# Second attention of a fused two-block kernel: another place for unit 0's scores, and another order of scores, values, maxima and copies

### What is the reference?

```python
def mla_attention(q_nope, q_rope, k_nope, k_rope, v, q_chunk_blocks, k_chunk):
    scale = (MLA_NOPE + MLA_ROPE) ** -0.5
    def block(args):
        qn, qr, qc = args
        mask = k_chunk[None, :] <= qc[:, None]
        s = (jnp.einsum('bqhd,bkhd->bhqk', qn, k_nope)
             + jnp.einsum('bqhr,bkr->bhqk', qr, k_rope)).astype(jnp.float32) * scale
        p = jax.nn.softmax(jnp.where(mask, s, -jnp.inf), axis=-1)
        return jnp.einsum('bhqk,bkhd->bqhd', p.astype(v.dtype), v)
    ...
```

### Which lines change?

Unit 0's scores take all of bank 3 (512 columns), and their last 16 columns go to the start of bank 4, behind which the scores of units 2 to 4 follow; unit 1 has bank 2 for itself. The order of scores is unit 0's 512 columns, unit 1, unit 0's last 16, and later units 2 to 4. The values of units 0 and 1 wait for the next head's unit 0 exponential alone and run before the next head's scores of units 2 to 4. VectorE copies outputs 0 and 1 before the maxima of units 2 to 4. ScalarE's exponential of unit 0 waits for the maximum of unit 0 alone. For the first head, the scores, maxima, scaling and exponentials are put in the same order.

```diff
 UNIT_COLS = (528, 400, 272, 144, 128)
-HEAD_KEYS = 512 - UNIT_COLS[1]
+BANK = 512
+TAIL_KEYS = UNIT_COLS[0] - BANK
@@ scores_b
-            at_ = (3 * 512 - HEAD_KEYS, 2 * 512, 4 * 512, 4 * 512 + 272, 4 * 512 + 416)[idx]
+            rest = 4 * BANK + TAIL_KEYS
+            at_ = (3 * BANK, 2 * BANK, rest, rest + UNIT_COLS[2], rest + UNIT_COLS[2] + UNIT_COLS[3])[idx]
@@ TensorE
-            def scores_of_b(h, idx):
+            def scores_of_b(h, idx, part=0):
...
-                if idx == 0:
+                nk = META + P * t
+                if idx == 0 and part == 0:
...
-                wait(pe, exp_done_b, 5 * (h - 1) + group_end(idx))
-                if idx == 0:
+                    wait(pe, exp_done_b, 5 * (h - 1) + 1)
                     wait(pe, o_taken_b, 5 * (h - 2) + 2)
-                s = scores_b(idx) if t else ps[:, 4, UNIT_COLS[2] + UNIT_COLS[3]:UNIT_COLS[2] + UNIT_COLS[3] + META]
-                for k0, k1 in ((HEAD_KEYS, META + P * t), (0, HEAD_KEYS)) if idx == 0 else ((0, META + P * t),):
-                    if idx == 0 and k0 == 0:
-                        wait(pe, o_taken_b, 5 * (h - 1))
-                    last = nc.tensor.matmul(s[:, k0:k1], q_b[rows, h % 4, q0:q0 + P], k_b[rows, h % 4, k0:k1],
-                                            start=True, stop=True)
-                last.then_inc(s_done_b, 1)
+                elif idx == 0:
+                    wait(pe, exp_done_b, 5 * h)
+                elif idx == 1:
+                    wait(pe, exp_done_b, 5 * (h - 1) + 2)
+                    wait(pe, o_taken_b, 5 * (h - 1))
+                elif idx == 2:
+                    pe.wait_ge(exp_done_b, 5 * h + 1)
+                rest = TAIL_KEYS + UNIT_COLS[2] + UNIT_COLS[3]
+                s = scores_b(idx) if t else ps[:, 4, rest:rest + META]
+                k0, k1 = ((0, BANK), (BANK, nk))[part] if idx == 0 else (0, nk)
+                last = nc.tensor.matmul(s[:, k0:k1], q_b[rows, h % 4, q0:q0 + P], k_b[rows, h % 4, k0:k1],
+                                        start=True, stop=True)
+                if idx or part:
+                    last.then_inc(s_done_b, 1)
+
+            def first_scores_of_b(h):
+
+                scores_of_b(h, 0), scores_of_b(h, 1), scores_of_b(h, 0, part=1)
@@ values_of_b
-                    pe.wait_ge(exp_done_b, 5 * (h + 1) + 2)
+                    pe.wait_ge(exp_done_b, 5 * (h + 1) + (2 if units[0] else 1))
@@ head_b, TensorE
                 if more:
-                    scores_of_b(h + 1, 0), scores_of_b(h + 1, 1)
+                    first_scores_of_b(h + 1)
...
+                for idx in range(2, 5):
+                    transposes_b(h, idx)
+                values_of_b(h, 0, 1).then_inc(pv_done_b, 2)
                 if more:
                     for idx in range(2, 5):
                         scores_of_b(h + 1, idx)
-                for idx in range(2, 5):
-                    transposes_b(h, idx)
-                values_of_b(h, 0, 1).then_inc(pv_done_b, 2)
@@ before the first head, TensorE
-            for idx in range(5):
+            first_scores_of_b(0)
+            piece_b(("q", 1))
+            for idx in range(2, 5):
                 scores_of_b(0, idx)
-            piece_b(("q", 1))
@@ head_b, VectorE
                     scale_b(h + 1, (0, 1))
+                take_output_b(h, 0), take_output_b(h, 1)
+                if more:
                     for idx in range(2, 5):
                         maximum_b(h + 1, idx)
-                take_output_b(h, 0), take_output_b(h, 1)
@@ before the first head, VectorE
-            for idx in range(5):
+            maximum_b(0, 0), maximum_b(0, 1)
+            scale_b(0, (0, 1))
+            for idx in range(2, 5):
                 maximum_b(0, idx)
-            scale_b(0, (0, 1))
@@ exps_b, ScalarE
-                act.wait_ge(max_done_b, 5 * h + group_end(idx))
+                act.wait_ge(max_done_b, 5 * h + (group_end(idx) if idx else 1))
@@ before the first head, ScalarE
+            exps_b(0, 0), exps_b(0, 1)
             hi_part(J_P + 2)
-            exps_b(0, 0), exps_b(0, 1)
```

### Where does the old version spend its time?

The page is one execution under the profiler, slowest core; times in us unless marked ns, Lnnn a source line. Parts: engine busy times, 40 slices in busy tenths (PEclk is TensorE's granted clock), DMA queues, the critical chain, the costliest instruction groups (busy, mean ns, idle before and its releaser), DMA issues.

```text
span 2022.1 us, 37421 instructions
## 1 busy us (share of the span) xinstructions
PE 2005.7 (99%) x13376; PEld 1805.3 (89%) x13376; DVE 1319.0 (65%) x2199; ACT 851.0 (42%) x1499; POOL 1165.4 (58%) x1395
## 2 busy tenths in 40 slices
PE   9999999999999999999999999999999999999998
PEld 9999899999999988899999998777788888988987
DVE  7777757857646868757857678765512457857654
ACT  5454433433423577634433425344432234433433
POOL 6454356666757522156676767744455556666764
PEclk9999999999999999999999999999999999999999
DMA  5222122232223211022232323322223222232322
GB/s 190 82 76 77 59 84 92 76 125 83 97 93 124 85 43 43 23 89 94 80 126 87 106 93 105 106 83 84 77 91 103 84 84 95 83 125 84 125 83 84
DMA packets 51986, 183.06 MB, mean 91 GB/s; under 512 B 5648, under 2 KB 7824, under 8 KB 51856
## 3 DMA queue, kind: packets, MB, share of 16 engines
q1 hardware_dynamic: 50304, 178.87, 26.6%
q10 hardware_dynamic: 1552, 2.42, 0.4%
HBM read 179.17 MB, written 2.10 MB: 90 GB/s over the span
## 4 chain that ended last, share of the span: by engine, by line
PE 95%; DVE 3%; ACT 1%; issue 1%; DMA 0%; POOL 0%; SPq 0%; DVEq 0%; ACTq 0%
PE ps L805 25%; PE ps L806 25%; PE ps L807 24%; PE ps L929 4%; PE ps L930 4%; PE ps L931 4%; PE ps L1180 2%; PE ps L1197 2%; PE ps L1090 1%; PE ps L1121 1%; PE ps L1190 1%; DVE small L1839 1%; PE ps L877 1%; DMA w_raw<-stream 0%; PE ps L1105 0%
## 5 line engine op out<-in xcount | busy, mean ns | idle before, releaser
L739 POOL TENSOR_TENSOR w_lo<-w_raw,w_hi 128x256 fp32r<-128x256 f32 x1140 | 963.5, 878 | 740.4 <-ACT w_hi L2256 730.1
L805 PE MATMUL ps<-x_hi,w_hi 128*128 128x264 f32 (+2 forms) x2504 | 822.9, 329 | 0.3 <-POOL w_lo L770 0.3
L806 PE MATMUL ps<-x_lo,w_hi 128*128 128x264 f32 (+2 forms) x2504 | 813.5, 325 | 0.0
L807 PE MATMUL ps<-x_hi,w_lo 128*128 128x264 f32 (+2 forms) x2504 | 812.3, 324 | 0.0
L805 PEld LDWEIGHTS ps<-x_hi,w_hi 128*128 128x128 f32 x2504 | 471.3, 188 | 50.2 <-issue 5.4
L806 PEld LDWEIGHTS ps<-x_lo,w_hi 128*128 128x128 f32 x2504 | 470.8, 188 | 42.1 <-issue 0.2
L807 PEld LDWEIGHTS ps<-x_hi,w_lo 128*128 128x128 f32 x2504 | 471.3, 188 | 39.6
L2256 ACT ACTIVATE w_hi<-w_raw 128x1024 fp32r<-128x1024 f32 x267 | 278.1, 1049 | 72.3 <-PE ps L807 56.6
L805 PE MATMUL ps<-g_hi,w_hi 128*128 128x264 f32 (+3 forms) x648 | 208.0, 321 | 1.8 <-DVE g_lo L1916 1.0
L806 PE MATMUL ps<-g_lo,w_hi 128*128 128x264 f32 (+3 forms) x648 | 205.9, 318 | 0.0
L807 PE MATMUL ps<-g_hi,w_lo 128*128 128x264 f32 (+3 forms) x648 | 205.7, 317 | 0.0
(11 more groups left out here) (278 smaller groups left out, 3049.4 us busy)
## 6 DMA issues: line engine op xcount, KB each, us to landing
w_raw<-stream SPq DMA_DIRECT2D x334, 512.0 KB, 3.4
h<-x_t SPq DMA_DIRECT2D x4, 528.0 KB, 6.9
out_t<-h SPq DMA_DIRECT2D x6, 256.0 KB, 2.3
scratch<-rotary_tables ACTq DMA_DIRECT2D x4, 264.0 KB, 5.3
out_t<-h ACTq DMA_DIRECT2D x2, 256.0 KB, 2.5
par<-params ACTq DMA_DIRECT2D x1, 342.0 KB, 4.7
scratch<-positions ACTq DMA_DIRECT2D x1, 256.0 KB, 2.7
cst<-shape_constants ACTq DMA_DIRECT2D x1, 193.0 KB, 6.1
```

What stands on the lines that cost most here:

```text
L739: last = nc.gpsimd.tensor_tensor(w_lo[:, ring(j), cols], w_raw[:, j % 4, cols], w_hi[:, ring(j), cols].bitcast(F32), ALU.subtract)
L805: nc.tensor.matmul(out_ap, w_hi[:, s, c], xh[:, k, cols], start=first, stop=False)
L806: nc.tensor.matmul(out_ap, w_hi[:, s, c], xl[:, k, cols], start=False, stop=False)
L807: return nc.tensor.matmul(out_ap, w_lo[:, s, c], xh[:, k, cols], start=False, stop=last)
```

### How fast was the old version?

| | before |
|---|---|
| median of 3 runs | 2024.88 us (2023.94 to 2025.12) |
| the profiled execution's own time | 2023.92 us |
| its span in the trace | 2022.1 us |
| TensorE matmul busy | 2005.7 us (99%) |
| TensorE weight load busy | 1805.3 us (89%) |
| VectorE busy | 1319.0 us (65%) |
| ScalarE busy | 851.0 us (42%) |
| GpSimd busy | 1165.4 us (58%) |
| chain that ended last | TensorE 95%, VectorE 3%, ScalarE 1%, issue 1% |

### What was expected?

The prediction took TensorE to bound the kernel, 2005.7 of 2022.1 us. Gains of 2.2 us in the heads and 1.0 us at the start, less 0.7 us of added columns, gave about 2.5 us: 2022.3 us, range 2018.5 to 2025.5.

### Faster or slower?

Run time stayed within half a per cent, up by 0.24%.

The changed kernel takes 2029.69 us, the median of 13 runs (2028.94 to 2032.60), against 2024.99 us for the kernel before in 13 runs (2023.43 to 2027.57). The ratio is 1.0024, with a 95% interval of 1.0016 to 1.0032: about 4.7 us slower. The profiled execution of the change took 2032.6 us, which is the slowest of the 13, so spans are compared here within the attention and not from end to end: its attention begins 2.8 us late (first score load at 718.05 us of the span against 715.28), on a stretch of the program that the change doesn't touch.

A forecast was written before the change was run, and what follows sets the result against it.

The forecast's parts named there:

- the gaps of the weight loads are what can be won: Second attention: the change can win only TensorE's gaps, 4.7 us before scores, 4.7 before values, 1.0 at start, some 10 us.
- both exponentials end sooner in even heads: Even heads where ScalarE idles: exponentials end some 0.6 us sooner, TensorE's gap before values mostly goes; some 5 heads by 0.35 us.
- the added columns cost 0.16 us a head but mostly hide: Unit 0's scores, 512 and 16 columns: some 0.16 us a head, mostly hidden in the copies' wait; 0.7 us doesn't hide.
- the new order only moves work: In the other heads the chain of scale, maxima and copies is only reordered, winning about nothing: 10 heads by 0.05 us.
- the start gives 1.0 us: Before the first head's transposes: three maxima leave the path, which takes the 1.0 us there.
- The way to slower that was named: Ahead of values where ScalarE is late: TensorE idles 0.25 us in 10 heads, 2027.4 us; slower by over 0.2%: chance 0.08.

### Why was the prediction wrong?

The main cause of the 4.7 us is that the change adds time on TensorE to every head, and TensorE had next to no idle time there to give back. There are two parts. **The turns**: the values load 64-column weights, everything around them 128-column weights, and putting the next head's short scores (units 2 to 4) between two groups of values makes two more turns from one width to the other. In the chain of waits the same scores take 1.03 us, not 0.83, and the same values 1.24 + 0.87 us, not 1.96: about 0.33 us in each of 12 heads, 4.0 us. With only one 16-key score moved there in the kernel before, the values and that score cost the same 0.35 us more, 4.0 us in all heads; that kernel took 2032.45 us, as waits at other places grew by a further 3.3 us. **The columns**: scores of 512 and 16 columns take 0.16 us more than 416 and 112 in each of 15 heads, 2.4 us; with these pieces alone the kernel before took 2027.70 us, of which 0.7 us arose ahead of the heads. Together 6.4 us, and some 0.8 us in one head. The gains were about 3.0 us.

Point by point:

- *That the gaps of the weight loads are what can be won, 4.7 us for the copies and 4.7 us ahead of the values.* This step failed, and the rest hangs on it. A load gap isn't idle time of the matmuls. A pass is one of the two matmuls of a float32 product; one of 416 columns lasts some 0.35 us (its loads in head 0 start that far apart) and its load 0.19, so 0.16 us of gap stand ahead of the load behind it when nothing waits. Ahead of values that follow transposes 0.17 us stand even in head 7 of the kernel before, where ScalarE's exponentials had ended 0.6 us earlier. In 11 of 15 heads the wait for the copies cost nothing. There the load that it held came 0.58 us behind the first score load, while the two passes ahead of it ran until 0.81 us. With no gap for the copies left and the wider pieces in, the first scores and the piece behind them (the projections that fill TensorE) took 1.75 + 1.48 = 3.23 us in head 6; with the wider pieces alone in the kernel before, where that gap stands, they took 1.53 + 1.67 = 3.20 us. What could be won was about 0.3 us ahead of the values in the even heads, 0.08 us at the copies in four and 0.4 us in all at the first transposes.
- *That both exponentials end sooner in even heads, worth 0.35 us in five heads.* Right in mechanism and nearly in size: the transposes of units 2 to 4, with the values' wait behind them, fell by 0.27 to 0.31 us in four heads (1.16 to 0.86 in head 6) and 0.1 to 0.2 in three. All heads together won 1.9 us. Taking the early exponential back in the changed kernel cost 4.1 us.
- *That the added columns cost 0.16 us a head but mostly hide, 0.7 us in all.* The price was right, the hiding wrong: 0.16 us in every head but four, where half of it hid, and 2.1 to 2.4 us in all against 0.7.
- *That the new order only moves work.* This term was put at nothing without a reason, and it is the largest, 4.0 us. A hint stood in the trace of the kernel before: the values' loads are 128x64, the scores' and transposes' 128 columns wide, and the values show a 0.17 us gap even where ScalarE was done.
- *That the start gives 1.0 us, as three maxima leave the path to the first transposes.* It gave 0.64, 5.79 to 5.15 us from the first score load to head 0's transposes, and not by the maxima: with unit 0's exponential waiting for both maxima again and the order at the start as changed it is 5.84 us. The early exponential won it.
- *The way to slower that was named, idle time ahead of the values because the short scores no longer fill the wait, 2027.4 us.* Not what made the change slow: those transposes with the wait behind them take 0.85 to 0.87 us in 12 of its 15 heads. But it is real and was priced far too low: with TensorE's order alone changed in the kernel before, it came out and the time was 2041.39 us. The change's early exponential pays for it. Head 4 shows a remainder: ScalarE has a weight copy ahead of the copy of the first transposes, which the second transposes need. Having nothing to do meanwhile, TensorE's load stood for 0.78 us there, the one large wait that the order made.

The sum by the trace: 4.1 for short scores and values (4.0 of it turns), 3.3 for first scores and piece (2.4 of it columns, 0.8 the wait in head 4), less 1.9 ahead of the values, 0.4 at the first transposes and 0.6 at the start, is 4.4 us by the unrounded numbers. The two traces differ by 4.4 us in these stretches, and the medians by 4.7.

What stays open: whether the order without turns would be faster on the changed banks. Putting the short scores directly ahead of the values removed the turns, and two heads fell by 0.33 us, below the kernel before (7.81 against 7.94 us), but elsewhere unit 0's exponential came later (0.65 to 0.7 us in heads 7, 8 and 12), as VectorE's maxima stand behind the copies of outputs that now come later, and the kernel took 2030.25 us. That order with the maxima ahead of the copies was not tried. A place for unit 0's last 16 columns outside bank 4 was not tried, and neither were the early exponential and the copies on the old banks, where two engines would be in one bank at once.

### What carries over to other kernels?

Before counting a gap of the weight loads as time to be won, take off what the matmul ahead of it lasts beyond its load; the chain of waits, with each group's time for the same passes in both places, is the safer view. Where a kernel mixes weight widths, keep groups of one width together: here each visit of another width between them cost about a third of a microsecond, for two passes of 16 columns as for all six of the short scores. And in a ring of engines an order that frees one wait delays the work behind it, so price both the wait that is freed and the work that filled it.

### What did the runs show of the hardware?

- A turn from 64-column to 128-column weights and back costs TensorE 0.33 to 0.35 us for two directions: 0.17 us of load idle on entering, and about as much before the next values. It is not the semaphore waits: values of units 0 and 1 and of units 2 and 3 also have waits between them, and run as one group of 30 passes in 1.96 us. And with the scores directly behind the transposes, both with 128-column weights, the transposes took 0.66 us where nothing waited, against 0.85 to 0.89 ahead of values. The width of the weights is what all these places have in common; the rows that the output covers change with it, and no run parts the two. The Trainium skill, TensorEngine Tiling (Array Packing), section Key Properties, says: "Changing tiling mode (not just tile) drains the TensorE". The 0.33 us fit that; that these two widths are two such modes is not shown by any run.
- A float32 pass of 16 columns takes as long as one of 80 or 112; loads of passes of 16 and 112 columns follow each other at the same 0.11 us. Going from 112 to 16 columns gave nothing back, and going from 16 to 80 cost nothing, while 64 columns fewer in the long piece saved 0.10 us a head.
- The releaser named at a gap can be of no weight. "0.28 us, for the copies" cost nothing in 11 heads, as the passes ahead of that load ran on for another 0.2 us, and "0.24 us, for ScalarE's exponential" in the changed kernel is the length of a 512-column pass beyond its load.
